# Attention of a hybrid backbone layer: the two prompt tiles of a head pair moved from places nine and ten to places four and eight

## The chip, the cores and the metric

The kernel runs on one core of one Trainium2 chip. The metric is the device time of one execution in microseconds (us), lower is better. The engines of the core are PE (TensorE: matmuls and transposes), PEld (its weight loads), DVE (VectorE), ACT (ScalarE), POOL (GpSimd) and SP (SyncE, which here issues most transfers). They run at the same time and wait for one another through semaphores; each works through its own instructions in the order in which they were written.

## What is computed

One layer of a diffusion backbone over 1024 sample tokens (a grid of 16 rows by 64 columns) and 256 prompt tokens: a modulated RMSNorm, one projection, a conv branch beside an attention branch, a merge, and an expert-choice mixture of 16 experts. The change touches the attention alone:

```
def context_attention(q, k, v):                      # prompt queries: prompt keys only
    s = jnp.einsum('bqhd,bkhd->bhqk', q, k).astype(jnp.float32) * (HEAD_DIM ** -0.5)
    p = jax.nn.softmax(s, axis=-1).astype(v.dtype)
    return jnp.einsum('bhqk,bkhd->bqhd', p, v)

# neighbourhood_attention, sample queries: a window of 8 rows x 16 columns
#   plus all 512 cached context keys, in one softmax
    s_loc = jnp.einsum('brnqhd,brnlhd->brnhql', qb, kg).astype(jnp.float32) * scale + bias[None]
    s_ctx = jnp.einsum('brnqhd,bphd->brnhqp', qb, k_ctx).astype(jnp.float32) * scale
    p = jax.nn.softmax(jnp.concatenate([s_loc, s_ctx], axis=-1), axis=-1).astype(v.dtype)
```

There are 8 heads of 64. All of it is in fp32.

## The kernel before

The heads are taken in four pairs (`HP = 4`). Within a pair the queries stand in ten tiles of 128 (`TILES`, L315 and L316). Tiles 0 to 7 are sample tiles, each two grid rows of queries. Their keys are 8 or 9 grid rows of 64 (`nr`): tiles 0, 1, 6 and 7 have 8, tiles 2 to 5 have 9. I write L8 and L9 for them (local tiles). Tiles 8 and 9 are the two prompt tiles, P: `nr` is 0, so no local scores and no bias, and 256 context keys in place of 512. The 40 tiles run as one software pipeline; `g` counts them, and `TILES[g % NTL]` tells what tile `g` is. The list sets the order on every engine, and nothing else does.

PE's loop (L873) does for every `g` one **round**:

```
                if g:
                    turn_weights(g - 1)
                if g + 1 < NP and LOC[g + 1]:
                    scores_local(g + 1)
                if g:
                    weigh(g - 1)
                if g + 1 < NP:
                    scores_context(g + 1)
```

So a round that turns tile t (transposes its softmax weights, L796) then makes the local scores of tile t+2 (L768; skipped where t+2 is a prompt tile), multiplies the weights of t by the values (`weigh`, L823), and makes the context scores of t+2 (L785). Meanwhile DVE (L1726) and ACT (L1299) do the softmax of tile t+1. DVE takes the maximum over its first context bank (`context_max`, L1713), copies the first turned group of t (`leave_ring`, L1723, or L1720 for a prompt tile), takes the second maximum, joins them (L1740), copies the remaining turned groups, adds the bias to the local scores of t+2 (`add_bias`, L1707), and scales the output of t (L1750) and the sums (L1730). ACT copies one turned group (L1280), makes the exponentials of t+1 (`exponentials`: L1264 local, L1266 context, each counted in `p_ok`), and copies the group called R (L1277; L1274 as well for nine key rows), which `weigh` needs for the ninth key row.

The context scores of all tiles use the same two PSUM banks, 3 and 4. `scores_context` therefore begins with a wait for `p_ok`, the exponentials of the tile before:

```
                if g:
                    pe.wait_ge(p_ok, 2 * g)
```

The turned groups, R and the output O of `weigh` pass through a ring of three banks (`ring_free`, L349): six uses for a local tile, three for a prompt tile. POOL sums the denominators (L586, L588), spreads the reciprocals (L590) and, at places 1 to 4 of a head pair, builds the next pair's bias (`bias_rows` L560, `bias_nine` L565). SP loads that pair's raw bias (L432), and at the last tile of the third head pair a first block of merge weights (L448). Once all 40 tiles are weighed, ACT and DVE split the normalised input for the merge (L1340, L1787, L1757).

Of the kernel before, what the change touches and what calls it, by code (L numbers as in the profile page):

```python
# [83 lines left out]
def backbone(nc, A, O):  # L84
    ctx = ExitStack()
    with ctx:
# [227 lines left out]
        HP = HEADS // 2  # L314
        TILES = [(i, r0 * GRID_W, nr, sl) for i, (r0, nr, sl) in enumerate(PAIRS)]  # L315
        TILES += [(len(PAIRS) + i, TS, 0, 0) for i in range(TP // P)]  # L316
        NTL = len(TILES)
        NP = HP * NTL
        LOC = [TILES[g % NTL][2] > 0 for g in range(NP)]
        NLOC = sum(LOC)  # L320
# [3 lines left out]
        def groups(g):  # L324

            nr = TILES[g % NTL][2]
            if nr == 0:
# [39 lines left out]
        def _(sp):  # L367
# [79 lines left out]

            sp.wait_ge(s_ctx, 3 * NTL)  # L448
            for k0, nk, src in ((0, 8, w_in[:, :, 2560:2560 + P]), (8, 8, w_in[:, :, 3584:3584 + P]),
# [96 lines left out]
        def _(pool):  # L546
# [13 lines left out]
            def bias_rows(hp, h):  # L560

                m = mask[:, 0:1, :].to_broadcast((P, SLOTS, GRID_W))
                nc.gpsimd.tensor_tensor(bias[hp % 2][h][0], braw[:, h, :, ::-1], m, ALU.add).then_inc(b14_ok, 1)
# [16 lines left out]
            for g in range(NP):  # L580
                hp, i = divmod(g, NTL)
                pool.wait_ge(p_ok, 2 * g + 2)
# [9 lines left out]
                if hp + 1 < HP and i == 1:  # L592
# [3 lines left out]
                    else:  # L596
                        pool.wait_ge(s_added, 2 * LOC0[NTL * hp])
                    bias_rows(hp + 1, 0)
# [1466 lines left out]
```

## Time and profile before

| | us |
|---|---|
| runs shown | 2805.42, 2807.86, 2807.99 (median 2807.86) |
| the profiled execution | 2806.03, of which span 2804.2 |
| mean granted TensorE clock, as a share of 2.4 GHz | 0.982 |
| PE busy in the span | 2677.7 (95%) |
| attention, from the turning of tile 0 to the last `weigh` | 449.83 to 696.87 |

The attention is 247 us of 2804 us. The projection and the conv come before it, the merge and the sixteen experts behind it. The page names for each engine its busy time, and for the chain of work that ended last the share of each engine and line. A table by stretches gives the busy time of the engines in each round. In a timeline a row is one instruction or several merged ones, and the bracket tells how long its engine sat idle before it and what released it.

### The profile page before, as it was taken

What the parts mean: (1) busy time and instruction counts of PE and PEld (TensorE: products, weight loads), DVE (VectorE), ACT (ScalarE), POOL (GpSimd) and SP (SyncE); (2) the same over time, 40 slices, a digit from 0 to 9 for tenths busy, and PEclk for the clock granted to TensorE, in tenths of its full rate; (3) what the DMA queues carried; (4) which work ended last, traced back from release to release, by engine and by line L of the source; (5) the groups of instructions that cost most, each with busy time, mean ns of one, the idle gap of its engine ahead of it and who ended that gap; (6) DMA issues with size and microseconds to landing.
All of it is one profiled execution on the core that took longest, in us unless ns stands there. A gap on an engine that the chain in (4) does not pass through costs nothing.

```text
span 2804.2 us, 49217 instructions
## 1 busy us (share of the span) xinstructions
PE 2677.7 (95%) x21611; PEld 2006.3 (72%) x21611; DVE 1698.2 (61%) x2007; ACT 1257.4 (45%) x1793; POOL 192.5 (7%) x180
## 2 busy tenths in 40 slices
PE   6999999999999999949999999999999999999994
PEld 3555577666666698737877787778777877887783
DVE  3699234666223244466776767676766766676664
ACT  4000134545212132245656565555655555555554
POOL 0000001110000000010110111011101100110000
PEclk9999999999999999969999999999999999999997
DMA  8222222001333372267887988798888988898884
GB/s 258 90 90 75 60 56 50 14 2 31 82 90 90 90 218 106 98 214 249 291 281 266 298 277 283 265 298 279 280 280 285 294 264 283 282 297 262 283 279 167
DMA packets 457503, 543.73 MB, mean 194 GB/s; under 512 B 26304, under 2 KB 409387, under 8 KB 457290
## 3 DMA queue, kind: packets, MB, share of 16 engines
q1 hardware_dynamic: 449610, 519.60, 56.9%
q0 software_dynamic: 7680, 20.98, 3.4%
q8 instruction: 172, 2.82, 0.4%
q14 instruction: 41, 0.34, 0.0%
HBM read 513.27 MB, written 27.28 MB: 193 GB/s over the span
## 4 chain that ended last, share of the span: by engine, by line
PE 88%; DVE 5%; ACT 2%; SPq 2%; DMA 2%; issue 1%; POOL 0%; DVEq 0%; ACTq 0%; POOLq 0%
PE bank L651 84%; PE bank L654 5%; DVE arena L1640 2%; SPq L387 1%; DMA arena<-in_w_attn_o 1%; DVE arena L1713 1%; ACT arena L1266 1%; ACT arena L1264 1%; ACT arena L1520 0%; DVE arena L1723 0%; DVE w_down L1757 0%; DMA arena<-xhat,arena 0%; DMA arena<-in_w_in 0%; SPq L465 0%; ACT w_up L1313 0%
## 5 line engine op out<-in xcount | busy, mean ns | idle before, releaser
L651 PE MATMUL bank<-arena 128*64 128x128 f32 (+8 forms) x3716 | 732.9, 408 | 24.0 <-ACT arena L1266 10.6
L1971 DVE TENSOR_TENSOR slot_lo<-slot,e_hi 128x2048 fp32r<-128x2048 f32 x256 | 579.2, 2289 | 166.2 <-ACT e_hi L1453 162.5
L651 PEld LDWEIGHTS bank<-arena 128*128 128x128 f32 (+3 forms) x3716 | 430.4, 164 | 290.9 <-issue 215.3
L1453 ACT ACTIVATE e_hi<-slot 128x2048 fp32r<-128x2048 f32 x256 | 481.5, 1918 | 0.0
L651 PE MATMUL bank<-e_hi,xe_hi 128*128 128x512 f32 x1024 | 418.2, 408 | 0.0
L651 PE MATMUL bank<-e_hi,xe_lo 128*128 128x512 f32 x1024 | 404.7, 395 | 0.0
L651 PE MATMUL bank<-slot_lo,xe_hi 128*128 128x512 f32 x1024 | 400.3, 391 | 0.0
L651 PE MATMUL bank<-slot,arena 128*32 128x128 f32 (+1 forms) x10240 | 363.4, 297 | 6.0 <-DVE arena L1981 3.5
L651 PEld LDWEIGHTS bank<-slot,arena 128*32 128x32 f32 x10240 | 285.2, 111 | 72.5 <-issue 34.0
L1975 DVE TENSOR_TENSOR slot_lo<-slot,e_hi 128x2048 fp32r<-128x2048 f32 x128 | 288.8, 2288 | 77.9 <-ACT e_hi L1455 77.9
L654 PE MATMUL bank<-arena 128*128 128x128 f32 (+3 forms) x1415 | 206.1, 279 | 55.0 <-DVE arena L1569 12.7
L1455 ACT ACTIVATE e_hi<-slot 128x2048 fp32r<-128x2048 f32 x128 | 239.3, 1911 | 29.7 <-PE bank L651 29.7
L654 PEld LDWEIGHTS bank<-arena 128*128 128x128 f32 (+3 forms) x1415 | 164.9, 144 | 114.2 <-issue 77.4
L651 PEld LDWEIGHTS bank<-e_hi,xe_hi 128*128 128x128 f32 x1024 | 191.9, 187 | 58.8 <-issue 16.1
L651 PEld LDWEIGHTS bank<-slot_lo,xe_hi 128*128 128x128 f32 x1024 | 192.3, 188 | 47.6
L651 PEld LDWEIGHTS bank<-e_hi,xe_lo 128*128 128x128 f32 x1024 | 192.5, 188 | 37.1
L1475 ACT ACTIVATE arena<-bank 128x256 f32<-128x256 f32 x128 | 49.1, 383 | 360.1 <-PE bank L651 360.1
L651 PE MATMUL bank<-e_hi,hT_hi 128*128 128x512 f32 x512 | 209.4, 409 | 0.0
L651 PE MATMUL bank<-e_hi,hT_lo 128*128 128x512 f32 x512 | 202.3, 395 | 0.0
L651 PE MATMUL bank<-slot_lo,hT_hi 128*128 128x512 f32 x512 | 200.0, 391 | 0.0
L1640 DVE SCALAR_TENSOR_TENSOR arena<-arena 128x1310 f32<-128x1310 f32 x120 | 189.9, 1583 | 4.0
L651 PE MATMUL bank<-h_up,w_up 128*128 128x512 f32 (+1 forms) x384 | 143.2, 373 | 2.0 <-DVE w_down L1757 1.3
(218 smaller groups left out, 2540.1 us busy)
## 6 DMA issues: line engine op xcount, KB each, us to landing
slot<-in_w_gate_e SPq DMA_DIRECT2D x128, 1024.0 KB, 5.7
slot<-in_w_up_e SPq DMA_DIRECT2D x128, 1024.0 KB, 9.1
slot<-in_w_down_e SPq DMA_DIRECT2D x128, 1024.0 KB, 6.9
arena<-in_w_in SPq DMA_DIRECT2D x68, 512.0 KB, 5.2
arena<-in_w_ada SPq DMA_DIRECT2D x48, 512.0 KB, 5.3
arena<-in_w_conv_pw SPq DMA_DIRECT2D x24, 256.0 KB, 5.7
arena<-in_w_attn_o SPq DMA_DIRECT2D x24, 256.0 KB, 5.3
yacc<-arena SPq DMA_DIRECT2D x10, 512.0 KB, 2.6
```

Of the source, the lines that this page charges most:

```text
L387: sp.dma_start(ws[s][:, k0:k0 + 4, :], w_ada[:, k0:k0 + 4, ds(n0, 2 * P)]).then_inc(ws_in[s], 16)
L651: return nc.tensor.matmul(out, lhsT, rhs, start=start, stop=stop)
L654: return nc.tensor.transpose(out, in_, ident[0:n, 0:n])
L1264: A_(Ploc[g % 2][h][:, 0:64 * nr], Ploc[g % 2][h][:, 0:64 * nr], ACT.Exp, bias=m, accum_out=sums[:, g % 2, h, 0:1])
L1266: A_(Pctx[g % 2][h][:, 0:n], bank[3 + h][:, 0:n], ACT.Exp, bias=m, accum_out=sums[:, g % 2, h, 1:2]).then_inc(p_ok, 1)
L1453: A_(halves(e_hi[c % 2])[:, :, rows4, :], halves(slot[q])[:, :, rows4, :], ACT.Copy).then_inc(ehi_ok, 1)
L1455: A_(e_hi[c % 2][:, 8 * h:8 * h + 8, :], slot[q][:, 8 * h:8 * h + 8, :], ACT.Copy).then_inc(ehi_ok, 1)
L1475: A_(sil[:, (c - 1) % 2, :], bank[(c - 1) % 2][:, 0:256], ACT.Silu).then_inc(silu_ok, 1)
L1640: V_.scalar_tensor_tensor(out=conv[:, k, :], in0=glu[:, k, t:t + CONV_W], scalar=dw[:, k, t:t + 1], in1=conv[:, k, :], op0=ALU.mult, op1=A ...
L1713: V_.tensor_reduce(mx[:, g % 2, h, 1:2], bank[3 + h][:, 0:n], AX_X, ALU.max).then_inc(c_max, 1)
L1971: V_.tensor_tensor(halves(slot_lo[q])[:, :, rows4, :], halves(slot[q])[:, :, rows4, :], halves(e_hi[c % 2])[:, :, rows4, :].bitcast(F32), ...
L1975: V_.tensor_tensor(slot_lo[q][:, rows8, :], slot[q][:, rows8, :], e_hi[c % 2][:, rows8, :].bitcast(F32), ALU.subtract).then_inc(elo_ok, 1)
```

## The change

One line is added; nothing else differs. It reorders the list of tiles, and with it the order on PE, DVE, ACT and POOL. The tiles themselves and their data are the same.

```
         TILES += [(len(PAIRS) + i, TS, 0, 0) for i in range(TP // P)]
+        TILES = [TILES[i] for i in (0, 1, 2, 8, 3, 4, 5, 9, 6, 7)]
         NTL = len(TILES)
```

A head pair was L8 L8 L9 L9 L9 L9 L8 L8 P P, and is L8 L8 L9 P L9 L9 L9 P L8 L8. (The new line moves every later line number up by one.)

PE, first head pair, before: the rounds that turn tiles 8 and 9, both prompt tiles. Each starts with four transposes (L654), then R (128x128), two local scores (128x512), `weigh` (64x128) and two context scores (128x512), up to the sixteen transposes of the next pair's first tile.

```order
L654 MATMUL bank<-arena 128x128 x4
L651 MATMUL bank<-arena 128x128
L651 MATMUL bank<-arena 128x512 x2
L651 MATMUL bank<-arena 64x128 x4
L651 MATMUL bank<-arena 128x512 x2
L654 MATMUL bank<-arena 128x128 x4
L651 MATMUL bank<-arena 128x128
L651 MATMUL bank<-arena 128x512 x2
L651 MATMUL bank<-arena 64x128 x4
L651 MATMUL bank<-arena 128x512 x2
L654 MATMUL bank<-arena 128x128 x16
```

The same engine, after: the round that turns the first prompt tile, at place 4, and the start of the next.

```order
L655 MATMUL bank<-arena 128x128 x4
L652 MATMUL bank<-arena 128x128
L652 MATMUL bank<-arena 128x64
L652 MATMUL bank<-arena 128x512 x2
L652 MATMUL bank<-arena 128x64
L652 MATMUL bank<-arena 64x128 x4
L652 MATMUL bank<-arena 128x512 x2
L655 MATMUL bank<-arena 128x128 x16
L655 MATMUL bank<-arena 64x128 x2
```

The round of a prompt tile now holds the scores of an L9 tile (the two 128x64 are its ninth key row), and a full local round follows it at once.

PE, first head pair, before: the two rounds without local scores, which turn L8 tiles (sixteen transposes, R, `weigh`, and the two context scores of a prompt tile, 128x256).

```order
L654 MATMUL bank<-arena 128x128 x16
L651 MATMUL bank<-arena 128x128
L651 MATMUL bank<-arena 64x128 x16
L651 MATMUL bank<-arena 128x256 x2
L654 MATMUL bank<-arena 128x128 x16
L651 MATMUL bank<-arena 128x128
L651 MATMUL bank<-arena 64x128 x16
L651 MATMUL bank<-arena 128x256 x2
```

After, the second of them turns an L9 tile, two places ahead of the second prompt tile.

```order
L655 MATMUL bank<-arena 128x128 x16
L655 MATMUL bank<-arena 64x128 x2
L652 MATMUL bank<-arena 128x128
L652 MATMUL bank<-arena 64x128 x18
L652 MATMUL bank<-arena 128x256 x2
```

The two rounds without local scores no longer stand side by side, and one of them ends with a ninth key row (the `x2` of its transposes and the 18 in place of 16), which needs the group R.

DVE, first head pair, before: the round that turns the first prompt tile, whose softmax work is that of the second.

```order
L1730 RECIPROCAL arena<-arena 128x2
L1713 TENSOR_REDUCE arena<-bank 128x1
L1720 COPY arena<-bank 128x2x256
L1713 TENSOR_REDUCE arena<-bank 128x1
L1740 TENSOR_REDUCE arena<-arena 128x2
L1707 ISA arena<-bank,arena 128x512
```

After, the same round at place 4; its two maxima are over the 512 context keys of an L9 tile.

```order
L1731 RECIPROCAL arena<-arena 128x2
L1714 TENSOR_REDUCE arena<-bank 128x1
L1721 COPY arena<-bank 128x2x256
L1714 TENSOR_REDUCE arena<-bank 128x1
L1741 TENSOR_REDUCE arena<-arena 128x2
L1708 ISA arena<-bank,arena 128x576
```

The kinds of instruction in that round stay; the softmax that it works on is now a local tile's, and the bias that it adds has nine key rows.

## Rows read from the trace of the kernel before

**Rows 1.** The page: busy time of PE; the chain that ended last.

```profile
PE 2677.7 (95%) x21611; PEld 2006.3 (72%) x21611; DVE 1698.2 (61%) x2007; ACT 1257.4 (45%) x1793; POOL 192.5 (7%) x180
...
PE 88%; DVE 5%; ACT 2%; SPq 2%; DMA 2%; issue 1%; POOL 0%; DVEq 0%; ACTq 0%; POOLq 0%
```

**Rows 2.** Table by stretches: rounds turning tiles 1 to 9, then 0.

```profile
core 0: us, PE busy (x) PEld busy (x) DVE busy (x) ACT busy (x) POOL busy (x), PEclk, DMA share, GB/s
...
456.89:463.46 6.57, 6.55 (x65) 4.90 (x63) 5.02 (x12) 3.72 (x10) 2.25 (x2) 1.00 0.44 86
463.46:470.55 7.09, 7.07 (x70) 5.31 (x68) 5.16 (x13) 3.98 (x11) 3.04 (x5) 1.00 0.23 39
470.55:477.66 7.11, 7.09 (x71) 5.32 (x69) 5.04 (x12) 3.99 (x11) 1.86 (x4) 1.00 0.47 93
477.66:484.75 7.09, 6.98 (x66) 4.72 (x64) 4.91 (x12) 3.98 (x11) 1.77 (x4) 1.00 0.00 1
484.75:491.75 7.00, 6.98 (x66) 4.73 (x65) 4.91 (x12) 3.88 (x11) 0.49 (x2) 1.00 0.01 2
491.75:497.52 5.77, 4.98 (x57) 4.01 (x55) 3.60 (x8) 3.61 (x10) 0.20 (x1) 1.00 0.00 0
497.52:502.60 5.08, 4.91 (x56) 4.00 (x54) 3.16 (x8) 1.79 (x6) 0.56 (x3) 1.00 0.01 3
502.60:506.68 4.08, 3.59 (x25) 1.71 (x23) 3.19 (x10) 1.30 (x5) 0.68 (x3) 1.00 0.00 0
506.68:512.87 6.19, 3.59 (x24) 1.71 (x23) 3.63 (x10) 3.13 (x9) 0.49 (x2) 1.00 0.00 0
512.87:519.43 6.56, 6.54 (x64) 4.90 (x62) 5.05 (x12) 3.62 (x10) 0.70 (x3) 1.00 0.00 1
```

**Rows 3.** Same columns: second head pair, third pair's first round, last pair.

```profile
512.87:575.41 62.54, 58.26 (x542) 41.31 (x541) 43.59 (x108) 32.98 (x94) 11.83 (x25) 1.00 0.09 16
575.41:583.47 8.06, 8.06 (x65) 6.62 (x64) 5.33 (x12) 3.61 (x10) 0.78 (x3) 0.79 0.01 2
...
639.38:696.87 57.49, 54.40 (x526) 40.20 (x524) 39.53 (x95) 30.14 (x86) 4.36 (x18) 1.00 0.01 1
```

**Rows 4.** Timeline, round of the second prompt tile, 506.68 to 512.87.

```profile
506.80 0.69 DVE L1713 TENSOR_REDUCE arena<-bank 128x1 f32<-128x512 f32 x1 [0.51 <-PE bank L651]
...
507.17 2.03 PE L651 MATMUL bank<-arena 128*128 128x128 f32 x14
...
508.72 0.16 DVE L1740 TENSOR_REDUCE arena<-arena 128x2 f32<-128x4 f32 x1
...
511.00 0.67 ACT L1266 ACTIVATE arena<-bank,arena 128x512 f32<-128x512 f32 x1
...
511.81 1.13 PE L651 MATMUL bank<-arena 64*128 64x512 f32 x4 [2.60 <-ACT arena L1266]
```

**Rows 5.** Timeline, round of tile 6 without local scores, 491.75 to 497.52.

```profile
494.60 1.97 PE L651 MATMUL bank<-arena 128*64 128x128 f32 x32 [0.45 <-DVE arena L1723]
...
496.07 0.67 ACT L1266 ACTIVATE arena<-bank,arena 128x512 f32<-128x512 f32 x1
...
496.88 0.70 PE L651 MATMUL bank<-arena 64*128 64x256 f32 x4 [0.32 <-ACT arena L1266]
```

**Rows 6.** Timeline, round of tile 4 (nine key rows), 477.66 to 484.75.

```profile
482.08 0.67 ACT L1266 ACTIVATE arena<-bank,arena 128x512 f32<-128x512 f32 x1
...
483.01 0.27 ACT L1277 ACTIVATE arena<-bank 128x128 f32<-128x128 f32 x1
483.33 0.20 PEld L651 LDWEIGHTS bank<-arena 128*64 128x64 f32 x4 [0.33 <-ACT arena L1277]
```

**Rows 7.** Timeline of POOL, first head pair: the first bias of the next.

```profile
461.13 2.10 POOL L563 TENSOR_TENSOR arena<-arena 128x896 f32<-128x896 f32 x1 [4.46 <-DMA arena<-rpbp]
```

**Rows 8.** Timeline, end of the attention: last `weigh`, first split of the merge.

```profile
696.21 0.66 PE L651 MATMUL bank<-arena 128*64 128x128 f32 x8 [0.18 <-DVE arena L1720]
...
696.99 3.90 ACT L1340 ACTIVATE h_up<-arena 128x1024 fp32r<-128x1024 f32 x4 [0.64 <-PE bank L651]
```

More of the change, by code:

```diff
@@ L316, in backbone @@
         TILES += [(len(PAIRS) + i, TS, 0, 0) for i in range(TP // P)]
+        TILES = [TILES[i] for i in (0, 1, 2, 8, 3, 4, 5, 9, 6, 7)]
         NTL = len(TILES)
```

## The prediction, made before the changed kernel ran

> **What bounds the kernel now.** I read the page first. PE is busy for 95% of the span and 88% of the chain that ended last lies on it [rows 1], so only work or idle time on PE can move the end. I then cut the attention into PE's rounds, since the change moves whole rounds and nothing outside. The reader is to see two kinds in [rows 2]. Where the round holds a local tile's turning and local scores, PE's busy time fills it (6.55 of 6.57, 7.07 of 7.09). In four rounds of a head pair it doesn't: the two without local scores (4.98 of 5.77, 4.91 of 5.08) and the two that turn a prompt tile (3.59 of 4.08 and of 6.19).
>
> The timeline says what ends those. In the round of the second prompt tile PE has done its small work (from 507.17, 2.03 us) and stands 2.60 us for the exponentials of the next local tile, since the context scores that it makes next go into the banks that these read [rows 4]. That softmax is a chain of fixed length: first maximum 0.12 us after the round begins at 506.68, joined maximum at 2.04, last exponential done at 4.99 (511.00 + 0.67). In the round of tile 6 the last exponential is done at the same 4.99 (496.07 + 0.67 - 491.75), and PE waits again, first 0.45 us for a copy and then 0.32 us for ACT [rows 5]. So a round takes the longer of PE's work and the softmax of the tile after it. A prompt round is short of PE work, and a prompt softmax is short.
>
> That gives the argument. Before, the two prompt tiles stand together: the round that turns the first has the short softmax of the second beside it, 4.08 us. Only one round in ten pairs a prompt tile's little PE work with a local tile's long softmax (6.19). After, both prompt tiles are followed by a local tile, and there are two such rounds.
>
> **The change, part by part.** No instruction is added or removed, so I price the ten rounds of a head pair in the new order. "Scores" is what the round makes for tile t+2, "softmax" the tile t+1.
>
> 1. Tile 0 (L8), scores L9, softmax L8: as before, 6.56 [rows 2].
> 2. Tile 1 (L8), scores P, softmax L9: the 5.77 us round, with nine key rows in the exponentials. An L9 softmax is done at 5.09 (482.08 + 0.67 - 477.66) and an L8 softmax at 4.99, so 5.87 [rows 2, 5, 6].
> 3. Tile 2 (L9), scores L9, softmax P: PE's work alone, 7.09 as in the round of tile 2 before [rows 2].
> 4. First P, scores L9, softmax L9: the 6.19 us round plus 0.10, 6.29. The ninth key row in the scores fits in the 2.60 us of idle time [rows 2, 4].
> 5. L9, scores L9, softmax L9: 7.11 [rows 2].
> 6. L9, scores P, softmax L9: removing the local scores gains little, because the ninth key row waits for R, which ACT copies only behind the exponentials. In the round of tile 4 PE goes on at 483.33, 5.67 us after the start [rows 6], and 1.42 us remain. Of them 1.06 are the context scores (511.81 to 512.87 in [rows 4] and the next round's start), which take 0.64 for a prompt tile (496.88 to 497.52) [rows 2, 5]. So 7.09 - 0.42 = 6.67.
> 7. L9, scores L8, softmax P: PE's work alone. The same work lies in the round of tile 4 with 0.33 us of waiting for R in it: 7.09 - 0.33 = 6.76, between that and 7.09 [rows 2, 6].
> 8. Second P, scores L8, softmax L8: 6.19 [rows 2].
> 9. and 10. L8, scores L8, softmax L8, twice: 6.56 less the ninth key row, which I take as the same 0.33: 6.23 each. The bounds are 6.19 (the softmax chain) and 6.56 [rows 2].
>
> The sum is 65.00 us. The ten rounds before make 62.54 [rows 2, 3]. That is **+2.46 us for each of the first three head pairs, 7.4 us together**. On DVE and ACT nothing else is queued into these waits: they hold the same kinds of work in the same places of a round, and the bias of an L9 tile is added behind the joined maximum, off the chain.
>
> The last pair ends differently. Before, it took 57.49 us [rows 3], since its last two rounds were short prompt rounds. After, rounds 1 to 8 take 52.54. The round of tile 6 then has neither scores: its `weigh` ends 4.82 us after the start (494.60 + 1.97 - 491.75) [rows 5]. The last, of tile 7, is the 5.08 us round less the 0.64 of context scores, 4.44 [rows 2]. That makes 61.80, **+4.3 us**. The merge starts from there as before: ACT begins its split 0.12 us after the last `weigh` [rows 8], and the first transfers of the merge are issued from the same event, so nothing behind takes this back.
>
> POOL and SP: places 1 to 4 still carry the next pair's bias. In the first pair its first piece, held up by its transfer, runs until 463.23 [rows 7]. Round 2 is now 0.7 us shorter, so the sum of the denominators of tile 2 and what DVE does behind it wait for that piece, by 0 to 0.7 us in a round that is PE's; I take 0.4. SP's bias loads and the merge weights hang on counts that are reached at about the same time, beside 60 us of slack.
>
> Sum without the clock: 7.4 + 4.3 + 0.4 = **12.1 us**.
>
> **The clock.** After the 2.60 us stand ahead of the third pair the granted clock was 0.79 in the next round, part of it at 1.2 in place of 2.4 GHz, and the round took 8.06 instead of 6.56 us [rows 2, 3]. After the stand ahead of the second pair it stayed 1.00 [rows 2], and so it did in the last pair [rows 3]. That is one fall in three, 1.5 us each. After, there are eight such stands (2.4 and 2.6 us, four times each). At one in three that is 2.7, so two more than before: +3.0 us. The bounds are none in all (-1.5) and all eight (+10.5).
>
> The Trainium skill (TensorE: Matmul & The Clock Gate, What's actually happening) has the halved clock as the default, from which activity releases the engine. By that rule all eight stands could cost a fall, and the sum would be 12.1 + 10.5 = 22.6; the trace agrees in one stand of three.
>
> Total +15.1 us, so 2821.1 for the profiled execution (2806.03). The four times before lie about 2806.8, and the median 2807.86 is 1.83 above the profiled one. I set it on the middle of the four: **2822 us**.
>
> **The rivals.**
>
> *Interleaving fills the waits: faster.* The prompt rounds starve PE and the local rounds fill it, so mixing them could let the one cover the other. PE idles 62.54 - 58.26 = 4.28 us in a head pair [rows 3]; all of it gained in four pairs would be 17 us: 2790. The mechanism would need the softmax of a local tile to be done within a prompt round's 3.59 us of PE work. It decides from there, and the chain of 4.99 us, which starts only when that tile's context scores are made, speaks against it [rows 2, 4]. What does gain from mixing, a full round beside a prompt's short softmax (rounds 3 and 7), already ran without idle time. The Trainium skill (Perfetto Trace Analysis, Optimization Strategy) advises interleaving regimes with different limits, which is this rival. 4%.
>
> *The full rounds are not PE's own: no change.* If rounds 3 and 7 are held at 7.1 us by the softmax and R of a local tile rather than by PE, a prompt tile's short softmax would free them. It would take 0.8 us off each of the eight rounds to bring +12 down to +6, about 2812. Against it: 7.07 of 7.09 us busy, and the 0.33 us wait for R where PE has a little less work [rows 2, 6]. Modelled matmul ends could hide some. 6%.
>
> *The clock falls at nearly every stand.* +20 to +27, 2827 to 2834. 8%.
>
> **How the numbers follow.** My forecast (+10 to +19) has 82%. Slower than 0.2% (5.6 us, about what a measurement here can tell from no change) come the forecast and the clock's rival: 0.90. Within it: 0.06. Faster: 0.04. The range takes the sum without any fall (2806 + 10.6, less 2 for the bounds of rounds 7, 9 and 10 and for the runs' spread) and five or six falls at the upper end: 2814 to 2829.
>
> **What would show it.** In the profile after: two rounds of 6.2 to 6.3 us in each head pair, each with 2.4 to 2.6 us of PE waiting for L1267 (ACT's context exponentials); no round of 4.08; a round of 6.67 ahead of the second prompt tile that waits for R; an attention of about 259 us plus 1.5 for each clock fall. A round after a prompt tile without that wait, or full rounds well under 6.7, would prove me wrong.

## The result, and the profile after

The changed kernel takes 2824.32 us (median of 2821.91 to 2825.57) where the one before, on the same chip, takes 2806.64: a ratio of 1.0061 [1.0049, 1.0073], so **17.7 us slower**. The forecast was 2822.

The profiled execution of after took 2821.91 us, 15.9 more than that of before. The page gives PE the same instructions and 3.3 us more busy time, and the chain the same shares but one point more on ACT and one less on DMA [rows 1].

```profile
PE 2681.0 (95%) x21611; PEld 2010.5 (71%) x21611; DVE 1699.0 (60%) x2007; ACT 1257.4 (45%) x1793; POOL 192.2 (7%) x180
...
PE 88%; DVE 5%; ACT 3%; SPq 2%; DMA 1%; issue 1%; POOL 0%; DVEq 0%; ACTq 0%; POOLq 0%
```

The table by stretches says where the time went. Four rounds of the first two head pairs come first, then the ten rounds of the third pair, the last pair, and the whole attention. The columns are those of [rows 2]: the stretch, its length, busy time of each engine, granted clock, share of the DMA engines.

```profile
475.57:484.02 8.45, 8.45 (x70) 6.95 (x69) 5.33 (x12) 3.98 (x11) 1.70 (x4) 0.80 0.01 3
497.46:504.18 6.72, 4.11 (x24) 1.71 (x23) 3.63 (x10) 3.13 (x9) 0.49 (x2) 0.92 0.00 0
504.18:511.41 7.23, 7.23 (x60) 5.42 (x58) 5.11 (x12) 3.61 (x10) 0.49 (x2) 0.84 0.00 0
...
571.75:579.32 7.57, 7.57 (x60) 5.76 (x59) 5.11 (x12) 3.61 (x10) 0.49 (x2) 0.80 0.01 2
585.67:592.24 6.57, 6.55 (x64) 4.90 (x63) 5.05 (x12) 3.61 (x10) 0.71 (x3) 1.00 0.01 2
592.24:598.12 5.88, 4.99 (x57) 4.01 (x55) 3.60 (x8) 3.72 (x10) 2.03 (x2) 1.00 0.01 1
598.12:605.10 6.98, 6.98 (x71) 5.33 (x69) 4.61 (x12) 2.04 (x7) 3.05 (x5) 1.00 0.01 2
605.10:611.39 6.29, 3.79 (x28) 2.29 (x26) 3.86 (x10) 3.23 (x9) 1.90 (x4) 1.00 0.00 0
611.39:618.50 7.11, 7.09 (x71) 5.32 (x69) 5.05 (x12) 3.98 (x11) 1.72 (x4) 1.00 0.01 2
618.50:625.17 6.67, 5.57 (x63) 4.43 (x61) 3.60 (x8) 3.98 (x11) 0.29 (x2) 1.00 0.00 0
625.17:631.93 6.76, 6.76 (x66) 4.74 (x65) 4.47 (x12) 2.04 (x7) 0.68 (x3) 1.00 0.01 4
631.93:638.12 6.19, 3.58 (x24) 1.71 (x23) 3.63 (x10) 3.13 (x9) 0.49 (x2) 1.00 0.00 0
638.12:644.47 6.35, 6.33 (x61) 4.31 (x59) 4.91 (x12) 3.61 (x10) 0.49 (x2) 1.00 0.89 230
644.47:650.82 6.35, 6.33 (x60) 4.31 (x59) 4.91 (x12) 3.62 (x10) 0.48 (x2) 1.00 0.09 20
650.82:712.50 61.68, 54.05 (x526) 40.14 (x524) 39.37 (x95) 30.23 (x86) 4.36 (x18) 1.00 0.01 1
449.19:712.50 263.31, 233.67 (x2146) 169.92 (x2144) 171.76 (x422) 129.12 (x368) 40.08 (x94) 0.97 0.10 22
```

The attention went from 247.04 us (449.83 to 696.87) to 263.31: +16.27, all of the difference. From its end to the span's end it is 2107.3 us before and 2107.6 after, so nothing is taken back. The third pair is free of clock falls. Its rounds are the ten of the prediction, with PE busy for 3.79 of 6.29 and 3.58 of 6.19 us in the two prompt rounds, and no round of 4.08 is left [rows 2].

The timeline shows the wait in the second of them.

```profile
632.05 0.69 DVE L1714 TENSOR_REDUCE arena<-bank 128x1 f32<-128x512 f32 x1 [0.69 <-PE bank L652]
...
632.42 2.03 PE L652 MATMUL bank<-arena 128*128 128x128 f32 x14
...
633.97 0.16 DVE L1741 TENSOR_REDUCE arena<-arena 128x2 f32<-128x4 f32 x1
...
636.25 0.67 ACT L1267 ACTIVATE arena<-bank,arena 128x512 f32<-128x512 f32 x1
...
637.06 1.13 PE L652 MATMUL bank<-arena 64*128 64x512 f32 x4 [2.60 <-ACT arena L1267]
```

Maximum 0.12 us after the round's start, joined maximum at 2.04, last exponential done at 4.99, and PE stands 2.60 us: [rows 4] again, in another place. In the list of waits for the attention (engine, line, releaser; us in total, times, longest) the first row is before's, the second after's:

```profile
PE bank L651 <- ACT arena L1266: 10.6, 10, 2.6
...
PE bank L652 <- ACT arena L1267: 22.1, 12, 2.6
```

I call such a wait of 2.5 to 2.6 us at the end of a prompt round a stand, and a clock fall a stretch behind it with a granted clock under 1.00. Four of the eight stands of after show a fall: both in the first and second pair, none in the third and fourth. The first four rows of the table show three of them: 8.45, then 6.72 and 7.23 together (the fall begins in the scores that end the prompt round), then 7.57. Against the same rounds without a fall they cost 8.45 - 7.11 = 1.34, 6.72 - 6.19 + 7.23 - 6.35 = 1.41, and 1.41 for the last with the 0.19 us that its prompt round (6.38) is over 6.19; the one not shown costs 1.33. Together that is 5.5 us.

### The profile page after: what moved, and what is told of

The parts are those of the page before. It is cut to its first block, busy times and chain, and to the rows that moved or that the text cites. A ratio compares the mean times of both kernels' runs of the same rounds, so it can differ in the third digit from the quotient of the medians.

```text
span 2820.1 us, 49217 instructions
## 1 busy us (share of the span) xinstructions
PE 2681.0 (95%) x21611; PEld 2010.5 (71%) x21611; DVE 1699.0 (60%) x2007; ACT 1257.4 (45%) x1793; POOL 192.2 (7%) x180
## 4 chain that ended last, share of the span: by engine, by line
PE 88%; DVE 5%; ACT 3%; SPq 2%; DMA 1%; issue 1%; POOL 0%; DVEq 0%; ACTq 0%; POOLq 0%
PE bank L652 83%; PE bank L655 5%; DVE arena L1641 2%; SPq L388 1%; ACT arena L1265 1%; DVE arena L1714 1%; ACT arena L1267 1%; DMA arena<-in_w_attn_o 1%; ACT arena L1521 0%; DVE w_down L1758 0%; DMA arena<-xhat,arena 0%; DVE arena L1724 0%; SPq L466 0%; DMA arena<-in_w_in 0%; ACT w_up L1314 0%
## 5 line engine op out<-in xcount | busy, mean ns | idle before, releaser
L652 PEld LDWEIGHTS bank<-arena 128*128 128x128 f32 (+3 forms) x3716 | 430.7, 164 | 303.4 <-issue 211.3
L655 PE MATMUL bank<-arena 128*128 128x128 f32 (+2 forms) x1415 | 208.7, 282 | 53.9 <-issue 12.7
L655 PEld LDWEIGHTS bank<-arena 128*128 128x128 f32 (+2 forms) x1415 | 167.9, 146 | 113.5 <-issue 77.7
```

Source lines behind the costliest of these rows:

```text
L652: return nc.tensor.matmul(out, lhsT, rhs, start=start, stop=stop)
L655: return nc.tensor.transpose(out, in_, ident[0:n, 0:n])
```

## The experiments

**Theory.** A round takes the longer of PE's own work and the softmax chain of the tile after it. A prompt round is short of PE work; what it costs depends on whether the tile behind it is a prompt tile or a local one. On top come clock falls after the stands. **Rivals:** it is the moving of prompt tiles as such that costs (more scattered loads of bias, other places on POOL and SP); the falls carry most of it; or mixing does pay, once the waits that it meets are taken away.

### The two prompt tiles in the middle, together

```
-        TILES = [TILES[i] for i in (0, 1, 2, 8, 3, 4, 5, 9, 6, 7)]
+        TILES = [TILES[i] for i in (0, 1, 2, 8, 9, 3, 4, 5, 6, 7)]
```

> Order L8 L8 L9 P P L9 L9 L9 L8 L8: both prompt tiles in the middle, but side by side. Theory of the waits (a prompt tile's little PE work beside a local tile's long softmax costs 2.5 us, once per such round): one such round per head pair as before, so rounds of 6.57, 5.88, 5.5, 4.1, 6.3, 7.1, 7.1, 7.0, 6.35 and 6.35 us, 62.2 in all against 62.5 before; the last pair 1.3 us longer. In all +0.4 us, and up to 2 us more for clock falls: 2806 to 2810. Rival (the place among the local tiles costs, by the bias on POOL or by the last pair): near the changed kernel's +15 to +18 us, 2820 to 2824.

Measured: 2807.55 us against 2806.56, ratio 1.0005 [0.9995, 1.0014]; the profiled execution, 2803.88, is one of the faster of runs that lie between 2802.71 and 2813.83. Third pair of this kernel, the rounds that turn tile 2 and both prompt tiles, then the pair and the attention; below them, from the timeline, the one of its four stands (one in each pair) that was followed by a fall:

```profile
587.51:592.82 5.31, 5.31 (x63) 4.45 (x61) 3.16 (x8) 2.04 (x7) 2.63 (x4) 1.00 0.02 3
592.82:596.89 4.07, 3.80 (x29) 2.30 (x27) 3.32 (x10) 1.30 (x5) 1.84 (x4) 1.00 0.00 0
596.89:603.18 6.29, 3.79 (x28) 2.29 (x26) 3.86 (x10) 3.24 (x9) 2.20 (x5) 1.00 0.00 0
581.64:643.64 62.00, 58.13 (x542) 41.33 (x540) 43.67 (x108) 33.00 (x94) 11.63 (x25) 1.00 0.10 27
449.01:695.60 246.59, 230.02 (x2146) 165.78 (x2144) 171.07 (x422) 129.30 (x368) 40.20 (x94) 0.99 0.11 24
```

```profile
538.79 1.13 PE L652 MATMUL bank<-arena 64*128 64x512 f32 x4 [2.49 <-ACT arena L1267]
539.85 3.83 PE L655 MATMUL bank<-arena 128*128 128x128 f32 x18
```

The eighteen transposes behind it take 3.83 us; behind the other three stands they take 2.40. A prompt round followed by a prompt tile takes 4.07 us, one followed by a local tile 6.29. Both tiles stand elsewhere than before and the attention is as long as before (247.04). So it isn't the moving; it is the parting.

### Only one prompt tile moved

```
-        TILES = [TILES[i] for i in (0, 1, 2, 8, 3, 4, 5, 9, 6, 7)]
+        TILES = [TILES[i] for i in (0, 1, 2, 8, 3, 4, 5, 6, 7, 9)]
```

> Order L8 L8 L9 P L9 L9 L9 L8 L8 P: one prompt tile moved, the other left last, so they stand apart. Theory of the waits: two rounds of 6.2 to 6.3 us per head pair, as in the changed kernel: 65.2 us per pair against 62.5, the last pair 1.8 us longer, 9.8 us in all, plus some 2 to 3 us of clock falls at seven stands in place of three: 2817 to 2821. Rival (each moved tile costs its share): half of the changed kernel's loss, 2814 to 2816. Rival (the last pair's end costs most): +2 to +4 us, 2809 to 2811.

Measured: 2823.39 us, ratio 1.0055 [1.0042, 1.0069]. As slow as after, 2.4 us above the upper end of what I expected, although the last pair still ends with a prompt round. The sum by rounds was not at fault: all seven stands of its profile were followed by a fall, and before's attention without its one fall, my 9.8 us and seven falls make 247.04 - 1.5 + 9.8 + 7 x 1.4 = 265.1 us beside the measured 265.46. The attention, the context scores behind the first stand in the table, and those of the first two in the timeline:

```profile
448.63:714.09 265.46, 239.17 (x2146) 172.18 (x2144) 172.07 (x422) 129.19 (x368) 40.17 (x94) 0.96 0.10 22
474.12:476.05 1.93, 1.93 (x5) 0.43 (x5) 0.17 (x1) 0.00 (x0) 1.64 (x3) 0.53 0.00 0
```

```profile
474.12 1.99 PE L652 MATMUL bank<-arena 64*128 64x512 f32 x4 [2.50 <-ACT arena L1267]
...
514.99 1.91 PE L652 MATMUL bank<-arena 64*128 64x512 f32 x4 [2.60 <-ACT arena L1267]
```

Right after a stand of 2.50 or 2.60 us the four score matmuls take 1.99 and 1.91 us in place of 1.13, behind the first at a granted clock of 0.53: TensorE is then nearly all at 1.2 GHz.

### PE kept busy in the stands

Fourteen transposes of the identity, whose result nobody reads, into a bank of the ring that is free there, ahead of the context scores that PE waits to make: in after and, the same edit, in before.

```
                 if g:
                     weigh(g - 1)
+                if g and g + 1 < NP and LOC[g] and not LOC[g - 1]:
+                    nxt = (g, groups(g)[0][0])
+                    ring_free(pe, nxt)
+                    for _ in range(14):
+                        tr(ring_bank(nxt)[:, 0:P], ident, P)
                 if g + 1 < NP:
                     scores_context(g + 1)
```

In after:

> The changed kernel with 14 extra transposes of the identity on PE, into a ring bank that is free, in each round that turns a prompt tile while a local tile's softmax runs: about 1.8 us of PE work inside the 2.5 us of waiting. It changes no wait. Theory that the clock falls come from these stands: no fall in the attention (four of 1.35 to 1.41 us in the changed kernel's profile), attention 263.3 - 5.5 = 257.8 us, time 4 to 7 us below the changed kernel's 2824.3, so 2817 to 2820. Rival (the falls have another cause, or the extra work doesn't count): as the changed kernel, 2822 to 2826.

In before:

> The kernel before with the 14 extra transposes on PE in the round that turns the second prompt tile, inside its 2.6 us of waiting; three such rounds. Theory of the clock falls: only the falls go, one to two of 1.4 us: 2803 to 2806. If the extra work instead gained as much here as in the changed kernel (10 us), something other than the clock would be behind it: 2796 to 2798.

Measured in after: 2813.97 us against 2806.56, ratio 1.0028 [1.0017, 1.0039], so some 10 us of the 17.7 are gone, 3 us more than I expected at most. In before: 2802.97 against 2805.08, 0.9992 [0.9983, 1.0001], 2.1 us less by the medians, with an interval that still holds no change. No fall is left in either profile. The attention of the one and of the other:

```profile
449.05:707.15 258.10, 241.37 (x2258) 176.34 (x2256) 170.79 (x422) 129.14 (x368) 40.05 (x94) 1.00 0.10 23
```

```profile
449.18:694.76 245.58, 234.25 (x2188) 168.68 (x2186) 170.88 (x422) 129.24 (x368) 40.16 (x94) 1.00 0.10 24
```

The first of the stands in after, with the fourteen transposes in it:

```profile
472.14 1.75 PE L655 MATMUL bank<-arena 128*128 128x128 f32 x14
474.70 1.13 PE L652 MATMUL bank<-arena 64*128 64x512 f32 x4 [0.82 <-ACT arena L1272]
```

The context scores still start when ACT's exponential releases them (L1272, which is L1267 five lines further down), and take 1.13 us. 258.10 - 245.58 = **12.5 us** is the price of the order without any clock in it; the sum of the prediction said 12.1. And in after the falls cost more than I thought. To see whether that was one chip or one draw, after itself and after with the transposes were run again, side by side on another chip.

> The changed kernel once more, beside the next two on one chip. 15 to 18 us above the kernel before. In its profile the attention is 257.8 us plus 1.4 us for each clock fall at a stand.

> The changed kernel with the extra transposes, once more. Its first timing lay 7.4 us above the kernel before, where the changed kernel lies 15 to 18 us above: 8 to 10 us gained, while the attention in the two profiles differs by 5.2 us. If the falls in the attention are all of it, an execution of the changed kernel has six to seven on the average (1.4 us each), and this lies 8 to 10 us below it again. If the first gap came from another chip, this lies 4 to 6 us below.

Measured: after 2824.53 us against 2805.69, ratio 1.0065 [1.0051, 1.0079]; with the transposes 2814.65, 1.0029 [1.0018, 1.004]: 9.9 us between them again, so it was not the chip. The profile of the first shows six falls in eight stands; its attention and that of the second:

```profile
449.40:715.11 265.71, 236.22 (x2146) 172.49 (x2144) 172.23 (x422) 129.12 (x368) 40.06 (x94) 0.96 0.10 22
```

```profile
448.90:707.04 258.14, 241.60 (x2258) 176.29 (x2256) 170.97 (x422) 129.30 (x368) 40.17 (x94) 1.00 0.10 23
```

7.57 us for six falls is 1.26 each, near the 1.33 to 1.41 read round by round. Of the 8.1 us between these two profiled executions (2822.59 and 2814.52) the attention has 7.57. By the medians 9.9 us would be seven or eight falls of eight on the mean of the executions; the profiles show four and six. Part of the 9.9 may lie elsewhere, and this stays open: the two profiles with transposes end the attention at the same time, and their experts begin at 1253.12 and 1256.72, with a granted clock of 1.00 between 1160 and 1200 us in the first and 0.91 in the second.

### The shared banks freed earlier

If the wait of a stand is for the context banks alone, it shrinks when ACT takes the two context exponentials of a tile ahead of its two local ones. They count on `xs1`, a semaphore of an earlier stage that stands at `NT` by then, and the context scores wait for it behind a local tile.

```
                 nr = TILES[g % NTL][2]
+                n = PAST if nr else TP
                 for h in range(2):
                     m = nmx[:, g % 2, h:h + 1]
-                    if nr:
-                        A_(Ploc[g % 2][h][:, 0:64 * nr], ...)
-                    n = PAST if nr else TP
-                    A_(Pctx[g % 2][h][:, 0:n], ...).then_inc(p_ok, 1)
+                    A_(Pctx[g % 2][h][:, 0:n], ...).then_inc(xs1 if nr else p_ok, 1)
+                if nr:
+                    for h in range(2):
+                        m = nmx[:, g % 2, h:h + 1]
+                        A_(Ploc[g % 2][h][:, 0:64 * nr], ...).then_inc(p_ok, 1)
...
-                if g:
+                if g and LOC[g - 1]:
+                    pe.wait_ge(xs1, NT + 2 * LOC0[g])
+                elif g:
                     pe.wait_ge(p_ok, 2 * g)
```

In after, and the same edit in before:

> The changed kernel, with ACT making the two context exponentials of a local tile ahead of its two local ones; PE's next context scores wait for those two alone. Same arithmetic in another order. Theory (the two score banks are free only at the end of the softmax chain, 4.99 us after the round's start; now at about 3.7): the two stands of 2.5 us per head pair shrink by 1.3 us each and the L8 round without local scores loses its 0.4; 3.0 us per pair, 11 us in all, and with stands of 1.2 us no clock falls (5.5 us): 2807 to 2814. Rival (the stand is set by something else in the softmax, as the maxima or the turning of the next tile): 2820 to 2826.

> The kernel before, with the context exponentials of a local tile ahead of its local ones and the next context scores waiting for these alone. Theory (the score banks decide): its one stand of 2.6 us per head pair shrinks to 1.2 and the first round without local scores from 5.77 to about 5.4; 1.75 us for each of three pairs and 0.4 for the last, 5.7 us, and no clock falls in the attention (1.4 us each, one in the profile): 2799 to 2802. Rival (those stands are set elsewhere): 2805 to 2808. If both orders gain as the theory says, the changed order stays about 7 us above this one.

Measured: after so edited 2807.88 us against 2806.56, ratio 1.0007 [0.9998, 1.0016], 16.4 us less than after's own median; before so edited 2798.46 against 2805.08, 0.9976 [0.9967, 0.9985]. In after the two prompt rounds of the third pair, each with the round behind it:

```profile
595.55:600.34 4.79, 3.80 (x29) 2.30 (x27) 3.69 (x9) 2.84 (x8) 1.14 (x1) 1.00 0.00 0
600.34:608.08 7.74, 7.07 (x71) 5.32 (x69) 5.11 (x13) 4.37 (x13) 2.47 (x6) 1.00 0.01 2
621.51:626.30 4.79, 3.59 (x25) 1.71 (x23) 3.46 (x9) 2.84 (x8) 0.00 (x0) 1.00 0.00 0
626.30:633.19 6.89, 6.33 (x61) 4.31 (x59) 4.98 (x13) 3.90 (x12) 0.97 (x4) 1.00 0.88 226
```

6.29 and 6.19 have become 4.79, and no clock falls. The rounds behind are longer by 0.63 and 0.54 us (7.11 and 6.35 before the edit): the local exponentials now end later, with them the sum of the denominators, and DVE's copy behind it keeps PE waiting.

```profile
602.53 0.85 PE L655 MATMUL bank<-arena 128*128 128x128 f32 x6 [0.67 <-DVE arena L1728]
```

So the stands, with the falls behind them, were most of what made after slow: with the stands cut from 2.5 and 2.6 us to 1.0 and 1.2, the order costs little against the old kernel. But the same edit helps the old order too: against the kernel before on its own chip the old order is then at -6.6 us and the changed one at +1.3, still 7.9 us apart.

### The best of it, in either order

Two more steps on before. First each head's context scores wait for their own bank only:

```
                 for h in range(2):
+                    if g and LOC[g - 1]:
+                        pe.wait_ge(xs1, NT + 2 * LOC0[g] - 1 + h)
+                    elif g:
+                        pe.wait_ge(p_ok, 2 * g - 1 + h)
```

> As the kernel before with context exponentials first, and each head's context scores waiting for its own bank only, not for both. Theory: the first of the two score matmuls starts 0.67 us earlier in a stand, which ends the round 0.5 us sooner, and the 0.49 us wait of the first prompt round goes: 0.8 us per head pair more, 2796 to 2800. Rival (the score matmuls are not on the path): as with context exponentials first alone, 2799 to 2802.

Measured: 2799.26 us, ratio 0.9977 [0.9968, 0.9986], no gain over context exponentials first alone (2798.46 on the same chip): the rival named there was right. The first scores start earlier, but the turning behind them waits for the local exponentials as before, and the prompt round takes 4.77 in place of 4.79 us.

Then ACT's copy of R stands between the context and the local exponentials. The local exponentials become a function of their own, and ACT's loop:

```
                 for kind in mine[1:]:
                     leave_ring(g - 1, kind)
+                if 0 < g < NP:
+                    local_exponentials(g)
```

> The last one, and ACT copies the group R between the context and the local exponentials. Theory: rounds of nine key rows that wait for R (0.33 and 0.24 us in two rounds per head pair) lose that wait, 0.6 us per pair: 2794 to 2798. Rival: the local exponentials end 0.6 us later and the turning of the next tile waits for them: same as the last one or 1 to 3 us slower.

Measured: **2795.55 us** against 2805.08, ratio 0.9964 [0.9952, 0.9976]: 9.5 us faster than before, the fastest of all. Its attention, and two rounds with nine key rows:

```profile
449.90:688.38 238.48, 229.74 (x2146) 166.26 (x2144) 170.54 (x422) 129.03 (x368) 40.09 (x94) 1.00 0.11 25
598.60:605.38 6.78, 6.76 (x66) 4.74 (x64) 4.92 (x12) 3.98 (x11) 1.77 (x4) 1.00 0.00 0
605.38:612.17 6.79, 6.77 (x67) 4.75 (x65) 4.91 (x12) 3.88 (x11) 0.48 (x2) 1.00 0.01 4
```

They took 7.09 and 7.00 [rows 2]; the wait for R [rows 6] is gone.

Last, the changed order with all of these edits, to give the rival that mixing pays its best case:

> The changed order with all three edits of ACT and of the score waits (context exponentials first, a wait for each head's bank, R copied between). Theory: both stands of a head pair shrink as before, and the L9 round without local scores no longer waits 0.85 us for R. 3 to 4 us a head pair less than the changed kernel, plus its clock falls: 16 to 22 us below it, 2802 to 2807 where the kernel before is at 2806. It still has two short stands per head pair where the old order has one, so it stays 4 to 8 us behind the old order with the same edits (9.5 us under the kernel before). Rival (with the softmax shortened, mixing the tiles pays): level with that or below, 2795 or less.

Measured: 2801.65 us against 2805.69, ratio 0.9986 [0.9977, 0.9995]. Its attention:

```profile
451.58:696.43 244.85, 231.50 (x2146) 166.71 (x2144) 169.48 (x422) 129.19 (x368) 40.13 (x94) 1.00 0.11 24
```

244.85 - 238.48 = 6.4 us behind the old order with the same edits and the clock at 1.00 in both; by the medians, each against the kernel before on its chip, it is 9.5 - 4.0 = 5.5 us. The rival falls.

## Why the prediction was right, point by point

**Rounds.** Rounds 1, 2, 4, 5, 6, 7 and 8 came within 0.01 us of their price (6.57, 5.88, 6.29, 7.11, 6.67, 6.76, 6.19). Round 3 is 6.98, not 7.09; rounds 9 and 10 are 6.35, not 6.23, inside their bounds: PE alone is busy for 6.33, so the ninth key row was worth 0.2 us there, where I had taken 0.33 from a wait. The third pair makes 65.15 (predicted 65.00), the last pair 61.68 (61.80).

**The wait for R in round 6** is there as foreseen: in the list of waits PE waits four times, once in each head pair, for ACT's copy of R, 0.85 us each.

```profile
PE bank L652 <- ACT arena L1278: 3.4, 4, 0.9
```

**POOL.** Round 3 took 7.09 in the first pair against 6.98 in the others, and DVE's reciprocal of tile 2 waits for POOL there. That is the cost taken at 0.4, and it was smaller, about 0.1.

```profile
462.58 0.17 DVE L1731 RECIPROCAL arena<-arena 128x2 f32<-128x2 f32 x1 [0.53 <-POOL arena L587]
```

**Sum without the clock.** 12.1 predicted; the two kernels without falls stand 12.5 us apart in the attention of their profiles. By the medians, each against the kernel before on its chip, they stand 7.4 + 2.1 = 9.5 us apart, or 9.0 + 2.1 = 11.1 with the second pair of runs.

**The clock was the term that I sized wrongly.** I took 2.7 falls of 1.5 us for eight stands, from one in three, and so +3.0 us over before. The profiles of after show four and six, that of the kernel with one tile moved seven of seven, each about 1.4 us. Four against before's one is 5.5 - 1.5 = +4.0, and 12.5 + 4.0 = 16.5 stands beside the 16.27 of the profiled attention. The median of +17.7 stands 1.4 above that, about one fall more. The transposes take some 10 us from after (17.7 - 7.4 = 10.3 by the first pair of runs, 9.9 by the second) and 2.1 from before, so the term was nearer +8 than +3 by the medians. One in three was the count of a single profile with three stands; I should have given "most of them" far more than 8%.

**Luck.** By the medians the sum without the clock was 1.0 to 2.6 us too high and the clock about 5 us too low. That 2822 lies only 2.3 us under the measured 2824.32 is in part these two errors cancelling; the mechanism of the rounds does not depend on it.

**The rivals.** Interleaving did not fill the waits; it made more of them, and it is 6.4 us behind even when the stands are cut. The Trainium skill (Perfetto Trace Analysis, Optimization Strategy) says that interleaving regimes in which different engines are the most contended may help. Mixing cost 17.7 us here, and the traces show that the light rounds were no such regime: in the prompt round of 6.29 us DVE is busy for 3.86 and ACT for 3.23. They were held by a chain of dependent steps, that of the next tile. Full rounds beside a short softmax did not go under 6.7 us, as argued. The rival of falls at nearly every stand came nearer the count than I did (four and six of eight in the profiles, up to seven or eight by the medians), but not the time: 2827 to 2834 added 1.5 us a fall to a sum that by the medians was a little too high.

## What to carry to other kernels

In a pipeline that is one tile deep, price each round as the longer of the engine's own work and the dependent chain of the next tile; a light tile costs little only where another light tile stands behind it, so keep such tiles together. Before reordering, look at what the waiting engine needs first: here the exponentials that free the shared banks, then the copy, then the rest. That gained 9.5 us with no work added on any engine.

## What the hardware showed that I had not expected

Stands of 2.5 to 2.6 us on PE were followed by a fall of TensorE's granted clock, towards 1.2 GHz, far oftener in the changed order than the trace of before suggested. With one stand in each head pair it was one of three (before) and one of four (both prompt tiles in the middle); with two in each pair it was four of eight and six of eight (after, twice) and seven of seven (one tile moved). Each fall was worth 1.3 to 1.5 us. Why the orders with two stands in each pair are hit more often, no run here shows; one in three could not simply be carried over to them. In the profile with seven of seven the four context scores behind the stands take 1.99, 1.91, 1.84, 1.71, 1.54, 1.38 and 1.21 us in turn, so the fall begins a little later behind each stand; what sets its start stays open too. Stands of 1.0 to 1.2 us, in the kernels with the context exponentials first, were followed by none (attention at a clock of 1.00); no length in between was tried. Fourteen transposes of the identity, 1.75 us in all, in an idle stretch of 2.5 to 2.6 us kept the granted clock of the attention at 1.00 in three profiles with 8, 3 and 8 stands, and the context scores behind them started no later, since PE was waiting there. The Trainium skill (TensorE: Matmul & The Clock Gate, Part 4: PE-mode transpose) says that transposes do not count as busy in the way that matmuls do. Here they were enough to keep the clock up: no fall in 16 stands with them in the changed order, ten falls in 16 without.
